# Block-sparse attention stage: where the pooled products sit, and one link of the softmax chain

**Profile.** The page is one execution under the profiler, slowest core; times in us unless marked ns, Lnnn a source line. Parts: engine busy times, 40 slices in busy tenths (PEclk is TensorE's granted clock), DMA queues, the critical chain, the costliest instruction groups (busy, mean ns, idle before and its releaser), DMA issues.

```text
span 1171.9 us, 16827 instructions
## 1 busy us (share of the span) xinstructions
PE 1149.0 (98%) x6777; PEld 1003.8 (86%) x6777; DVE 811.6 (69%) x880; ACT 620.9 (53%) x799; POOL 81.9 (7%) x114
## 2 busy tenths in 40 slices
PE   8999999999999999999999999999999999999997
PEld 7978998889987899999888888888777888888886
DVE  6897668756877668787458777547776747777743
ACT  7666446436477566565345444436456547444432
POOL 7101100200000000000000000002600000000000
PEclk9999999999999999999999999999999998999999
DMA  8654233334664445654656655655633534666560
GB/s 259 193 156 149 96 108 109 108 109 155 221 198 146 144 162 164 196 184 177 220 175 188 207 180 181 214 180 188 197 108 127 180 108 127 192 202 182 178 214 36
DMA packets 144420, 193.95 MB, mean 166 GB/s; under 512 B 6168, under 2 KB 121240, under 8 KB 144344
## 3 DMA queue, kind: packets, MB, share of 16 engines
q1 hardware_dynamic: 143144, 188.43, 49.9%
q0 software_dynamic: 1200, 4.46, 1.1%
HBM read 191.82 MB, written 1.05 MB: 165 GB/s over the span
## 4 chain that ended last, share of the span: by engine, by line
PE 83%; DVE 9%; ACT 4%; issue 3%; DMA 0%; DVEq 0%; ACTq 0%
PE banks L1344 23%; PE banks L1378 19%; PE banks L1326 13%; PE banks L1347 11%; PE banks L1363 3%; DVE wlo L1956 3%; PE banks L1354 2%; PE banks L1615 1%; ACT whi L1675 1%; PE banks L1502 1%; PE banks L1489 1%; PE banks L1392 1%; PE banks L1573 1%; PE banks L1333 1%; PE banks L1570 0%
## 5 line engine op out<-in xcount | busy, mean ns | idle before, releaser
L1956 DVE TENSOR_TENSOR wlo<-raw,whi 128x2048 fp32r<-128x2048 f32 (+1 forms) x178 | 406.6, 2292 | 123.9 <-ACT whi L1675 123.8
L1675 ACT ACTIVATE whi<-raw 128x2048 fp32r<-128x2048 f32 (+1 forms) x179 | 340.1, 1903 | 252.8 <-PE banks L1347 147.3
L1344 PE MATMUL banks<-xhl,whi 128*128 128x512 f32 x1232 | 396.5, 403 | 1.6 <-DVE y5l L2289 1.3
L1347 PEld LDWEIGHTS banks<-xhl,wlo 128*128 128x128 f32 x1232 | 231.4, 188 | 54.6
L1347 PE MATMUL banks<-xhl,wlo 128*128 128x256 f32 x1232 | 242.6, 278 | 0.0
L1344 PEld LDWEIGHTS banks<-xhl,whi 128*128 128x128 f32 x1232 | 189.0, 189 | 8.7 <-issue 5.8
L1326 PE MATMUL banks<-xhl,whi 128*128 128x256 f32 x912 | 165.5, 284 | 1.1 <-DVE xhl L1984 0.6
L1326 PEld LDWEIGHTS banks<-xhl,whi 128*128 128x128 f32 x912 | 142.0, 192 | 2.0 <-DVE xhl L1984 1.0
L1326 PE MATMUL banks<-xhl,wlo 128*128 128x256 f32 x456 | 129.0, 283 | 0.0
L1378 PE MATMUL banks<-whi,hh 128*128 128x512 f32 x264 | 102.9, 390 | 0.0
L1378 PE MATMUL banks<-wlo,hh 128*128 128x512 f32 x264 | 102.7, 389 | 0.0
(11 more groups left out here) (369 smaller groups left out, 1537.1 us busy)
## 6 DMA issues: line engine op xcount, KB each, us to landing
raw<-in_w_in SPq DMA_DIRECT2D x40, 1024.0 KB, 5.3
raw<-in_w_up SPq DMA_DIRECT2D x22, 1024.0 KB, 5.4
raw<-in_ffn_w_gate SPq DMA_DIRECT2D x22, 1024.0 KB, 5.3
raw<-in_ffn_w_up SPq DMA_DIRECT2D x22, 1024.0 KB, 5.3
raw<-in_ffn_w_down SPq DMA_DIRECT2D x22, 1024.0 KB, 5.1
raw<-in_w_down SPq DMA_DIRECT2D x11, 1024.0 KB, 5.1
raw<-in_w_out SPq DMA_DIRECT2D x8, 1024.0 KB, 5.2
raw<-in_xa_wkv SPq DMA_DIRECT2D x8, 1024.0 KB, 5.5
```

The source lines that it names most:

```text
L1344: pe.matmul(bank(b[m]), wh[:, k, m * P:(m + 1) * P], both[:, k, :, :].rearrange("p a t -> p (a t)"), start=(k == 0), stop=(k == KD - 1), s ...
L1347: ins = pe.matmul(bank(b[m])[:, 0:T], wl[:, k, m * P:(m + 1) * P], Xh[:, k, :], start=False, stop=(k == KD - 1), skip_group_check=True)
L1675: act.activation(columns(whi, c, part), columns(raw, c, part), ACT.Copy).then_inc(act_done, 1)
L1956: dve.tensor_tensor(columns(wlo, c, part), columns(raw, c, part), columns(whi, c, part), ALU.subtract).then_inc(dve_done, 1)
```

**Timings so far.**

| | before |
|---|---|
| median of 3 runs | 1172.26 us (1172.22 to 1172.81) |
| the profiled execution's own time | 1173.59 us |
| its span | 1171.9 us |
| TensorE (PE) busy | 1149.0 us, 98% |
| VectorE (DVE) busy | 811.6 us, 69% |
| ScalarE (ACT) busy | 620.9 us, 53% |
| GpSimd (POOL) busy | 81.9 us, 7% |
| mean granted clock of TensorE | 0.995 |
| chain that ended last | PE 83%, DVE 9%, ACT 4%, issue 3% |

**Task.**

```python
def second_block(...):                       # cut
    h = rmsnorm_2(x, mix_pre_g[l])
    proj = h @ w_in[l]                       # q, k, v (512 columns each), p_in (512)
    attn = moba_attention(to_heads(q), to_heads(k), to_heads(v), slopes)   # 8 heads of 64
    pool = multiscale_pool(p_in, pool_w[l], pool_scale[l])
    y = jnp.concatenate([attn, pool], axis=-1) @ w_out[l]
    x = x + rmsnorm_2(y, mix_post_g[l])

def multiscale_pool(p, pool_w, pool_scale):
    # group g: trailing mean over 2, 4, 8, 16 positions minus the token (d),
    # then a 128x128 map per group and a scale per channel
    y = jnp.einsum('bsgc,gcd->bsgd', d, pool_w)
    return y.reshape(B, S, C) * pool_scale
```

**Modification.** The division `pn` of the first head of each lane, a link of its own before, is put at the end of the first link. The pooled products move from the middle of chunk `c + 2` to the middle of chunk `c + 1`, and from banks 0 and 1 to banks 2 and 3, so that chunk `c + 2` is now the next user of their banks. The hook between `pl_h` and `pl_l` is gone.

```diff
@@ heads_of(kind, heads)
         links = [[("pe", "sc", kind, heads[0]), ("dve", "sm", kind, heads[0]), ("act", "ex", kind, heads[0])],
                  [("dve", "pn", kind, heads[0])]]
+        if kind == "moba":
+            links = [links[0] + links[1]]
@@ build_plan
     mm(c)
-    mm(c + 1)
-    pl.take(("pl_mm",), (0, 1), ("pl_l",))
-    mm(c + 2, mid=[("pe", "pl_mm"), lambda: low_part(True), ("act", "pl_h"), hook, ("dve", "pl_l")])
+    pl.take(("pl_mm",), (2, 3), ("pl_l",))
+    mm(c + 1, mid=[("pe", "pl_mm"), lambda: low_part(True), ("act", "pl_h"), ("dve", "pl_l")])
+    mm(c + 2)
     mm(c + 3)
@@ pool_bank(g)
-            return bank(g % 2)[:, (g // 2) * T:(g // 2 + 1) * T]
+            return bank(2 + g % 2)[:, (g // 2) * T:(g // 2 + 1) * T]
```

**Effect.** Run time stayed within half a per cent, up by 0.26%.

| | before | changed |
|---|---|---|
| median of 9 runs each | 1172.59 us | 1176.34 us |
| lowest to highest | 1172.22 to 1175.08 us | 1173.33 to 1176.90 us |
| the profiled execution's own time | 1173.59 us | 1176.90 us |
| its span | 1171.9 us | 1175.2 us |

The ratio of the changed kernel to the one before is 1.0026, with a 95% interval of 1.0016 to 1.0036: slower by 0.16 to 0.36%. It is not the quotient of the two medians, which are 3.75 us apart (1.0032). In the tables of the page the busy times hardly move (TensorE 1149.0 and 1149.6 us, VectorE 811.6 and 811.5 us): the same work is done, and 2.7 of the 3.3 us by which the span is longer are time in which TensorE does nothing.

The account below looks back on a forecast made before the run. TensorE was taken to bound the kernel; 0.8 us from the first division's wait and 1.4 us from the clock dip made 2.2 us, so 1172.3 - 2.2 = 1170.1 us, between 1167.5 and 1173.2.

Parts of the forecast that it names:

- The wait for the first division: TensorE's wait for the first heads' division: 0.7 us of 1.5 us expected to stay, a gain of 0.8 us.
- The wait for the pooled evacuation: TensorE's wait at chunk c + 2 for the pooled products to leave their banks: taken as unchanged at 1.3 us.
- the way to a slower time: ScalarE evacuation behind second heads' exponentials: chunk c + 2 waits 3 us longer, 1.7 us dip, about 1176; slower by over 0.2%: 0.15.
- That only waits and a dip could change: Around the change on TensorE: no work is removed, so only three waits (1.5, 1.3, 1.2 us) and a 1.7 us dip can shrink.
- The dip of the clock: TensorE's granted clock at 0.66 over 5 us after the first wait, 1.7 us lost: most expected to go, 1.4 us gained.

**Why the prediction of 1170.1 us was wrong.**

The forecast was 2.2 us faster, by a wait 0.8 us shorter and 1.4 us less in a dip of the granted clock, with the other waits as before. The kernel got slower, by 0.26% or 3.1 us (the medians are 3.75 us apart). The main cause: TensorE now waits 2.9 instead of 1.3 us until the pooled products are out of their banks, because their evacuation stands behind other work on ScalarE.

**The wait for the first division: right.** TensorE waited 1.5 us for the division of the first heads' softmax. The prediction said that the joined division would end sooner, that the transposes would also be placed a quarter chunk sooner, and that 0.7 us of the 1.5 us wait would stay. Measured: 0.7 us.

**The wait for the pooled evacuation: this is the step that failed, and the main cause.** The pooled products are taken out of their banks by ScalarE and then VectorE, and the next writer of these banks waits for that. The prediction took this wait as unchanged, at 1.3 us; it named the second heads' exponentials and a weight split that would stand ahead in the queues, but weighed them as even with the head work that had been taken out from between the two evacuations. It became 2.9 us. The products ended at 846.5 us, and ScalarE began their evacuation at 848.6, behind a weight rounding, a copy and the exponentials of head 3. A wait grown behind those exponentials had been named as the way to a slower time, with a wait longer by 3 us and a total of 1176 us; the time came out near there, but in part by luck, as the wait grew by only 1.5 us, and a wait of 0.6 us and a dip at the end of the stage, and a second visit of head products, were not in that sum. That it is the order and not the place or the banks is shown: with both parts of the change kept, but the rounding put ahead of the first heads' copy and head 1's transposes and head 3's scores behind the pooled products, the wait was gone and the kernel took 1172.85 us, 0.9992 (0.9983 to 1.0001) of the kernel before instead of 1.0026. With only the rounding ahead 3.1 us of wait were left, with only the transposes and scores held back 2.0 us (one run), so two different things held the same instruction.

**What the joined division moved elsewhere was left out.** The prediction counted it only at its own wait. Because the transposes came a link sooner, the weight rounding of chunk `c + 3` slipped from 838.65 to 845.1 us on ScalarE, and that rounding is one of the two things that held the pooled evacuation. With the division joined and the pooled products left where they were, the pooled wait already grew to 2.3 us, and the kernel was no faster (1.0002 of before). The join also acts on heads 4 and 5, where it put the last heads' steps closer together and brought a new wait of 0.6 us at the end of the stage; with heads 4 and 5 left as before, that wait was gone.

**That only waits and a dip could change: false.** The prediction said that no work is removed, so that only these losses can shrink; it left out how the work is cut up. The products of heads 2 and 3 with the values, one visit between dense matmuls before, became two, and a visit costs about 0.9 us with one head or with both: 0.8 us more over the stage. With the pooled products moved and the division left alone this was so too (5.7 us instead of 4.85), and with the join alone it was not (4.9 us), so it goes with the move.

**The dip of the clock: 1.4 us were taken off, and 1.6 us came on.** The prediction tied the dip at 842 us to the wait ahead of it, and so let most of it go with the wait. It did go, but the granted clock fell to 0.50, which is 1.2 GHz, at the 2.9 us wait (1.6 us lost) and again behind the last waits (1.7 us lost). A dip is not a fixed price of a wait either: with heads 4 and 5 left as before, a wait of 2.8 us had none behind it in the profile. Nor is the stage the only place: between 900 and 1000 us the mean granted clock was 0.97 before and 0.98 changed, so the mean over the whole program, 0.995 in both profiles, does not show the dips of the stage. In the nine runs of the changed kernel the one with the highest mean granted clock, 0.998, took 1173.33 us, and seven with 0.995 or 0.996 took 1175.2 to 1176.9 us. Of 31 later runs of the kernel before, those with 0.998 took 1172.3 to 1172.5 us. So about 1 us of the loss is there in the runs with the fewest dips (single runs compared, so a rough size), and the rest comes with a lower mean granted clock.

The account is from two profiles: in the stage 1.35 us more of waits, 1.6 us of dips and 0.8 us of the second visit make 3.75 us, where the stage is 3.5 us longer (71.1 and 67.6 us) and the whole span 3.3 us. Of these only the 2.9 us wait and its cause were taken away by an experiment. Why the granted clock falls behind one wait and not behind another, and whether the new wait at the end makes its dip likelier, is not settled by the runs.

**What to carry to other kernels.**

When an instruction moves to an earlier place in a fixed order, list for each engine what now stands ahead of it in the queue and when each of those ends; a wait that stays the same distance in chunks can still double. A step that is joined to another may push an unrelated piece of work (here a weight rounding) behind a chain that is not ready, so look for what has slipped, not only for what has come sooner. Count too how often the small work interrupts the dense matmuls: one visit cut in two cost 0.8 us here, with no wait to show for it. And where one reordering does not help, two things may hold the same instruction: try them together before the mechanism is given up.

**What the runs showed of the hardware.**

ScalarE took its work in the order in which it was issued: with the pooled products done at 846.5 us it went through a copy and the two exponentials of head 3 first, and in the kernel where only the weight rounding was put ahead it sat idle until 847.9 us for head 3's exponentials, although the pooled products, whose evacuation stood behind them, had ended at 846.5. The Trainium skill says so too: "ACT/DVE are strict FIFO" (TensorE: Matmul & The Clock Gate, Architectural detail: the array is 16× 32×32, not 1× 128×128); for ScalarE these traces agree.

The granted clock fell to half after quite short losses of work: before, after one wait of 1.5 us, and in the changed kernel at the end of a wait of 2.9 us and after waits of 0.6 and 1.2 us with 0.9 us of work between them. With heads 4 and 5 left as before it stayed at 1.00 through a wait of 2.8 us. Which waits are followed by a dip changes from kernel to kernel, and the mean granted clock of one kernel changes from run to run (0.995 to 0.998 in nine runs of the changed one). At 1.6 to 1.7 us a dip is more than half of the 3.1 us that the change cost. The Trainium skill describes a gate with just two rates, 1.2 and 2.4 GHz (TensorE: Matmul & The Clock Gate, What's actually happening); the stretches of 2 us with a granted clock of 0.50 and of 1.00 agree, and those between them hold a change from one to the other.

A visit of head products between dense matmuls took 1.13 us with both heads and 1.12 us with one, from the start of the last dense matmuls ahead of it to the next dense matmul.
